# Projections of the first two blocks issued piece by piece of x, their weights loaded ahead of it

## What was changed

Head 0's weights for q and k are loaded ahead of block 0 of x, and block 1 of x comes in four pieces as well. For steps 0 and 1 a new function, `pe_first`, issues the matmuls of ga, q and k for each channel group as its piece arrives. In step 0 the first zero matmuls are 34 in place of 14, with 4 in place of 8 between pieces; the gate results ga and a go to `O` and the values v to `X`, outside the ring. In step 1 the state update of step 0 moves behind the gate projection, ga of block 2 moves from before r to behind the first half of v, and the gate projection of step 2 behind the output; ga of the sample tokens moves behind both halves of r. ScalarE's and VectorE's programs follow the new order.

```diff
@@ -378,11 +378,9 @@
 
     def pool_program(e):
 
-        for j in range(4):
-            e.dma_start(out=xT[:, 2 * j:2 * j + 2, 0:BLK],
-                        in_=xb_d[0, :, j * 1024:(j + 1) * 1024].rearrange("p (c t) -> p c t", c=2)).then_inc(
-                ld_x0[j].s, ld_x0[j].up(by=16))
-        for j in (1, 0, 2):
+        pool_weights(e, 0, 1)
+        pool_pieces(e, 0)
+        for j in (0, 2):
             pool_weights(e, 0, j)
         e.memset(ident_f[:], 1.0).then_inc(const_pool.s, const_pool.up("i1"))
         e.memset(U4[:], 1.0).then_inc(const_pool.s, const_pool.up("u1"))
@@ -397,7 +395,8 @@
                         base=0, channel_multiplier=-1).then_inc(const_pool.s, const_pool.up("U4"))
         e.wait_ge(const_pool.s, const_pool.at("m1"))
         e.memset(msk[:, :, 0:1], 0.0).then_inc(const_pool.s, const_pool.up("msk"))
-        for b in range(1, 4):
+        pool_pieces(e, 1)
+        for b in range(2, 4):
             e.dma_start(out=xT[:, :, b * BLK:(b + 1) * BLK],
                         in_=xb_d[b].rearrange("p (c t) -> p c t", c=8)).then_inc(ld_x[b].s, ld_x[b].up(by=16))
         pool_ebl(e, steps[0], 0)
@@ -474,6 +473,12 @@
             e.wait_ge(norm_act.s, norm_act.at(ti, "x"))
             e.tensor_tensor(y[0:m, YD:D], y[0:m, YD:D], lnb[0:m, YD:D], op=ALU.add).then_inc(y_pool.s, y_pool.up(ti))
 
+    def pool_pieces(e, b):
+        for j in range(4):
+            e.dma_start(out=xT[:, 2 * j:2 * j + 2, b * BLK:(b + 1) * BLK],
+                        in_=xb_d[b, :, j * 1024:(j + 1) * 1024].rearrange("p (c t) -> p c t", c=2)).then_inc(
+                ld_xp[b][j].s, ld_xp[b][j].up(by=16))
+
     def pool_t1(e, p):
         for j in range(2):
             e.wait_ge(rstd_act.s, rstd_act.at(p.s, "r"))
@@ -535,16 +540,9 @@
     def pe_program(e):
 
         e.wait_ge(const_dve.s, const_dve.at("zero"))
-        pe_zeros(e, 14)
-        bank = pe_bank(e, ("ga", 0), ga_act, 0)
+        pe_zeros(e, 34)
         e.wait_ge(const_dve.s, const_dve.at("wga"))
-        for c in range(8):
-            if c % 2 == 0:
-                e.wait_ge(ld_x0[c // 2].s, ld_x0[c // 2].at())
-            mm = e.matmul(bank[0:16, :], lhsT=wga[:, c, :], rhs=xT[:, c, 0:BLK], start=(c == 0), stop=(c == 7))
-            if c % 2 == 1 and c < 7:
-                pe_zeros(e, 8)
-        mm.then_inc(fill_done.s, fill_done.up("ga", 0))
+        pe_first(e, steps[0])
         e.wait_ge(const_dve.s, const_dve.at("wlr"))
         pe_a(e, steps[0])
         pe_zeros(e, 8)
@@ -565,37 +563,64 @@
             e.matmul(X[:, 0:512], lhsT=ATb[0][:, 0, :], rhs=ATb[0][:].rearrange("p c t -> p (c t)"), start=True,
                      stop=True)
 
+    def pe_first(e, st):
+
+        s, b = st.s, st.b
+        if b == 0:
+            bank_of["ga", 0] = O[:, 0:512]
+            pe_wait_weights(e, st, st.wq)
+        else:
+            pe_bank(e, ("ga", b), ga_act, b)
+        pe_bank(e, ("q", s, 0), qe_dve, s, 0)
+        pe_bank(e, ("k", s, 0), ke_dve, s, 0)
+        for c in range(8):
+            if c % 2 == 0:
+                e.wait_ge(ld_xp[b][c // 2].s, ld_xp[b][c // 2].at())
+            x = xT[:, c, b * BLK:(b + 1) * BLK]
+            mg = e.matmul(bank_of["ga", b][0:16, :], lhsT=wga[:, c, :], rhs=x, start=(c == 0), stop=(c == 7))
+            if c == 7:
+                mg.then_inc(fill_done.s, fill_done.up("ga", b))
+            for name, base in (("q", st.wq), ("k", st.wk)):
+                mm = e.matmul(bank_of[name, s, 0], lhsT=wu[0][:, base + c * 128:base + (c + 1) * 128], rhs=x,
+                              start=(c == 0), stop=(c == 7))
+                if c == 7:
+                    mm.then_inc(fill_done.s, fill_done.up(name, s, 0))
+            if b == 0 and c % 2 == 1 and c < 7:
+                pe_zeros(e, 4)
+
     def pe_gla(e, st, p):
         s = st.s
         if s == 1:
 
             pe_mm1(e, p, 0)
-            pe_update(e, p, 0)
-            e.wait_ge(ld_x[1].s, ld_x[1].at())
-            pe_ga(e, 1)
-        pe_fm(e, st, "q", 0)
-        if s == 1:
+            pe_first(e, st)
             pe_a(e, st)
-        elif p is not None:
+        elif s > 1:
+            pe_fm(e, st, "q", 0)
             pe_mm1(e, p, 0)
-        pe_fm(e, st, "k", 0)
-        pe_early(e, s)
-        if st.u == 0 and 0 < st.b < 3:
-            e.wait_ge(ld_x[st.b + 1].s, ld_x[st.b + 1].at())
-            pe_ga(e, st.b + 1)
-        if s > 1:
+            pe_fm(e, st, "k", 0)
+            pe_early(e, s)
+        if s == 2:
+            e.wait_ge(ld_x[3].s, ld_x[3].at())
+            pe_ga(e, 3)
+        if p is not None:
             pe_update(e, p, 0)
         pe_fm(e, st, "r", 0)
+        pe_fm(e, st, "r", 1)
         if s == 0:
             e.wait_ge(s_dve.s, s_dve.at("xs"))
             pe_ga(e, 4)
-        pe_fm(e, st, "r", 1)
-        if 0 < s and s + 1 < 16:
+        if 1 < s and s + 1 < 16:
             pe_a(e, steps[s + 1])
         pe_mid(e, s)
         pe_v(e, st, 0)
+        if s == 1:
+            e.wait_ge(ld_x[2].s, ld_x[2].at())
+            pe_ga(e, 2)
         if p is not None:
             pe_output(e, p, 0)
+        if s == 1:
+            pe_a(e, steps[2])
         pe_v(e, st, 1)
         pe_late(e, s)
         if p is not None:
@@ -636,7 +661,10 @@
 
     def pe_a(e, st):
 
-        bank = pe_bank(e, ("a", st.s), gate_act, st.s, 0, "x")
+        if st.s == 0:
+            bank = bank_of["a", 0] = O[:, 512:1024]
+        else:
+            bank = pe_bank(e, ("a", st.s), gate_act, st.s, 0, "x")
         e.wait_ge(ga_act.s, ga_act.at(st.b))
         e.matmul(bank, lhsT=wlr[:, st.u * 128:(st.u + 1) * 128], rhs=gaT[:, st.t0:st.t0 + BLK], start=True,
                  stop=True).then_inc(fill_done.s, fill_done.up("a", st.s))
@@ -671,7 +699,10 @@
 
         if i == 0:
             pe_wait_weights(e, st, st.wv)
-        bank = pe_bank(e, ("v", st.s, i), v_dve, st.s, i)
+        if st.s == 0:
+            bank = bank_of["v", 0, i] = X[:, i * 512:(i + 1) * 512]
+        else:
+            bank = pe_bank(e, ("v", st.s, i), v_dve, st.s, i)
         for j in range(2):
             for c in range(8):
                 t0 = st.t0 + (2 * i + j) * 128
@@ -914,18 +945,18 @@
             st = steps[s]
             p = steps[s - 1] if s > 0 else None
             if st.gla:
-                if st.u == 0 and 0 < st.b < 3:
-                    act_ga(e, st.b + 1)
+                if s == 2:
+                    act_ga(e, 3)
 
                 for j in range(2):
                     act_silu_r(e, st, j)
-                    if s == 0 and j == 0:
-                        act_ga(e, 4)
+                if s == 0:
+                    act_ga(e, 4)
                 act_sample_first(e, s)
 
                 e.activation(out=warm[:, 2 * s:2 * s + 1], in_=one_t[:], func=AF.Exp).then_inc(warm_act.s, warm_act.up(s, "exp"))
-                if s == 0:
-                    act_ga(e, 1)
+                if s < 2:
+                    act_ga(e, s + 1)
                 if s + 1 < 16:
                     act_gla_gate(e, steps[s + 1], p)
                 elif p is not None:
@@ -1208,11 +1239,13 @@
                 if s > 1:
                     dve_state(e, p, 0)
                 dve_mid(e, s)
-                if 0 < s and s + 1 < 16:
+                if 1 < s and s + 1 < 16:
                     dve_scan(e, steps[s + 1], 0)
                 dve_small(e, s)
                 dve_v(e, st, 0)
                 dve_v(e, st, 1)
+                if s == 1:
+                    dve_scan(e, steps[2], 0)
                 dve_late(e, s)
             else:
                 dve_v(e, st, 0)
```

More of the change, by code:

```diff
@@ L228, in build_program @@
     ld_x = [sig(f"ld_x{b}") for b in range(5)]
-    ld_x0 = [sig(f"ld_x0_{j}") for j in range(4)]
+    ld_xp = [[sig(f"ld_x{b}_{j}") for j in range(4)] for b in range(2)]
     ld_w = [[sig(f"ld_w{i}_{j}") for j in range(4)] for i in range(2)]
```

## What the kernel has to compute

```python
h = jnp.einsum('btd,de->bte', x, w_in)          # all projections of x
gq, gk, gv, gr, ga, hq, hf, hi, hr, mg_a, mg_b = jnp.split(h, SPLIT_POINTS, axis=-1)
a_logit = jnp.einsum('btr,rk->btk', ga, w_gate_lr) + b_gate_lr
log_alpha = jax.nn.log_sigmoid(a_logit) / GLA_TAU
o_a, s_gla_new = _chunk_gated_linear(q, k, v, log_alpha, s_gla)   # 4 heads of 128 x 256
o_a = _head_rmsnorm(o_a, gla_norm_g) * jax.nn.silu(gr)
...  # the same for the HGRN branch (8 heads), then merge, output projection, LayerNorm
```

## The kernel as it stood

| what | value |
|---|---|
| median of 3 runs | 858.96 us (857.31 to 860.2) |
| the profiled execution's own time | 860.1 us |
| its span on the slowest core | 858.2 us (cores: 853.4 to 858.2) |
| TensorE busy | 818.9 us, 95% |
| VectorE, ScalarE, GpSimd busy | 56%, 53%, 39% |
| granted TensorE clock, slowest core | 0.988 |
| share of the chain that ended last on TensorE | 80% |

### Profiler output for the unedited kernel

The page is one execution under the profiler, slowest core; times in us unless marked ns, Lnnn a source line. Parts: engine busy times, 40 slices in busy tenths (PEclk is TensorE's granted clock), DMA queues, the critical chain, the costliest instruction groups (busy, mean ns, idle before and its releaser), DMA issues.

```text
span 858.2 us, 18019 instructions; the slowest of 8 cores (853.4 to 858.2 us)
## 1 busy us (share of the span) xinstructions
PE 818.9 (95%) x5762; PEld 474.1 (55%) x5762; DVE 484.1 (56%) x958; ACT 456.6 (53%) x752; POOL 330.7 (39%) x365
## 2 busy tenths in 40 slices
PE   7999999999999999999999999899999999999993
PEld 2446565656566565556655656455555555555441
DVE  1346667666666678767767866833212122214997
ACT  2367476666566687668668677714111111113664
POOL 4033444444444456454445554623212221111333
PEclk9999999999999999999999999999999999999997
DMA  8972633625544525452732653251518220113633
GB/s 123 159 138 81 142 106 101 147 87 137 116 126 94 115 83 100 105 100 87 159 96 62 122 126 85 83 105 55 116 28 147 50 47 12 42 50 105 273 142 126
DMA packets 52330, 89.66 MB, mean 104 GB/s; under 512 B 29344, under 2 KB 34912, under 8 KB 51088
## 3 DMA queue, kind: packets, MB, share of 16 engines
q1 hardware_dynamic: 42704, 59.16, 22.6%
q0 software_dynamic: 9536, 29.36, 21.5%
HBM read 85.18 MB, written 26.28 MB: 130 GB/s over the span
## 4 chain that ended last, share of the span: by engine, by line
PE 80%; DVE 8%; issue 5%; DMA 3%; ACT 2%; DVEq 0%; POOLq 0%; SPq 0%; POOL 0%; ACTq 0%
PE R L666 28%; PE R L884 25%; PE R L678 13%; DVE xt L1435 2%; PE X L708 2%; PE O L723 2%; PE O L728 1%; DVE P L1285 1%; DMA kd<-keT 1%; PE O L900 1%; DVE S L1366 1%; DVE yt L1461 1%; PE R L692 1%; DMA xT<-xb 1%; DVE keT L1236 1%
## 5 line engine op out<-in xcount | busy, mean ns | idle before, releaser
L666 PE MATMUL R<-xT,wu 128*128 128x512 bf16 x1280 | 295.1, 382 | 1.3 <-DVE QI L1248 1.3
L666 PEld LDWEIGHTS R<-xT,wu 128*128 128x128 bf16 x1280 | 122.6, 98 | 137.9 <-issue 7.0
L678 PE MATMUL R<-wu,xT 128*128 128x256 bf16 x1024 | 121.9, 272 | 2.0 <-DVE S L1366 0.7
L480 POOL TENSOR_TENSOR G<-G,rst 128x512 f32<-128x512 f32 x64 | 87.2, 1380 | 94.5 <-ACT rst L1075 94.5
L884 PE MATMUL R<-xT,wu 128*128 128x413 bf16 (+1 forms) x640 | 120.8, 341 | 1.8 <-DVE S L1366 1.4
L884 PE MATMUL R<-onT,wu 128*128 128x413 bf16 (+1 forms) x640 | 118.7, 338 | 0.0
L457 POOL TENSOR_TENSOR mT<-m,thb 128x413 bf16<-128x413 f32 (+1 forms) x40 | 42.2, 1055 | 172.4 <-DVE thb L1424 172.4
L678 PEld LDWEIGHTS R<-wu,xT 128*128 128x128 bf16 x1024 | 97.3, 98 | 20.3 <-issue 7.3
L1420 DVE SCALAR_TENSOR_TENSOR m<-tha,R 128x413 f32<-128x413 bf16 (+1 forms) x40 | 23.4, 586 | 143.2 <-PE R L884 143.2
L1148 ACT ACTIVATE tha<-R 128x413 bf16<-128x413 f32 (+1 forms) x40 | 20.7, 518 | 145.7 <-PE R L884 145.7
L503 POOL TENSOR_TENSOR Sbf<-P,EbL 128x512 bf16<-128x512 f32 x64 | 65.8, 1036 | 68.5 <-DVE P L1285 65.1
(11 more groups left out here) (150 smaller groups left out, 1111.6 us busy)
## 6 DMA issues: line engine op xcount, KB each, us to landing
S<-s SPq DMA_DIRECT2D x32, 512.0 KB, 3.6
s<-S SPq DMA_DIRECT2D x32, 512.0 KB, 3.2
wu<-wh POOLq DMA_DIRECT2D x16, 512.0 KB, 7.4
wu<-fw POOLq DMA_DIRECT2D x8, 1024.0 KB, 9.8
xt<-xtok SPq DMA_DIRECT2D x16, 512.0 KB, 7.3
y<-yt SPq DMA_DIRECT2D x16, 512.0 KB, 2.6
wu<-wg POOLq DMA_DIRECT2D x12, 512.0 KB, 11.0
xT<-xb POOLq DMA_DIRECT2D x3, 1024.0 KB, 28.9
```

What stands on the lines that cost most here:

```text
L480: e.tensor_tensor(G[p.w2][:, j, :], G[p.w2][:, j, :], rst[:, 0 if p.gla else j, :], op=ALU.mult).then_inc(t1_pool.s, t1_pool.up(p.s, j))
L666: mm = e.matmul(bank, lhsT=wu[st.slot][:, col:col + 128], rhs=xT[:, c, st.t0:st.t0 + BLK], start=(c == 0), stop=(c == 7))
L678: mm = e.matmul(bank[:, j * 256:(j + 1) * 256], lhsT=xT[:, c, t0:t0 + 128], rhs=wu[st.slot][:, st.wv + c * 256:st.wv + (c + 1) * 256], sta ...
```

## Timing with the edit

Change in run time: +0.85%.

| what | before | after |
|---|---|---|
| median | 859.58 us (6 runs) | 865.34 us (6 runs, 864.2 to 869.83) |
| ratio of after to before | | 1.0085, 95% interval 1.0059 to 1.0111 |
| the profiled execution's own time | 860.1 us | 869.83 us |
| span of its slowest core (all cores) | 858.2 us (853.4 to 858.2) | 868.1 us (858.5 to 868.1) |
| TensorE busy on that core | 818.9 us, 95% | 826.4 us, 95% |

The change made the kernel slower by 0.6 to 1.1%. The ratio leaves disturbed runs out, so it is not the quotient of the two medians.

The account below looks back on a forecast made before the run. TensorE, 95% busy and hardly waiting from step 2, bounds the kernel, so the first 55 us decide: step 0 gains 0.6 us, ScalarE gives it back, step 1 is nearly even; sum about +0.3, so 859.2 us, range 856.3 to 862.0.

Parts of the forecast that it names:

- the first piece: Step 0: the first piece of x lands at some 12.5 to 13 us against 8.7, behind 512 KB of weights.
- the way to slower that it named: Step 0: weights delay x more, its first piece landing at about 15 us, which makes 862; slower overall had chance 0.19.
- the wait for the transposed keys: Step 1: TensorE's wait of 1.83 us for the transposed keys goes; about 0.6 us for the gate's copy replaces it.
- the wait for QI: Step 1: TensorE's wait of 1.35 us for QI grows to about 3, since q's bank is still taken.
- the sum of step 0: Step 0 up to r on TensorE: r begins at 22.9 us against about 23.5, 0.6 us gained.
- the time of the four pieces: Step 0: ten matmuls of 0.22 us for each of three pieces, six for the last, 7.8 us, to 20.4.
- ScalarE's give-back: Step 0: the sample's gate copy stands behind both Silus, so the sample projections start about 0.7 us later than before.
- nearly even: Step 1: the keys' wait of 1.83 us goes, about 0.6 us for the gate's copy comes, QI's grows to about 3.

## Afterwards

### Why the prediction was wrong

It forecast 859.2 us and no measurable change; the kernel took 865.34 us, 0.85% more than before, outside the range given.

**The main cause.** Two independent costs make up the loss. The weights of q and k ahead of x make the first piece land 4.6 us later (first gate matmul at 12.62 against 8.04 on the mean of the cores); the kernel before with that load order alone took 862.43 us, about 3.6 us more. What the changed order gains behind the landing does not make up for it: the scores of step 0 begin 3.3 us late. And in step 1 TensorE waits 3.28 us for the PSUM bank of q, and six of the eight cores run at half clock there (1.7 us on the mean): with step 0 put back as before, the loss was 3.5 us (862.24 us), and with q and k of step 1 moved to two banks outside the ring as well it was gone (858.66 us, ratio to before 0.9996). Each edit alone gave a little over 3 us.

**What held.** The forecast put the first piece at 12.5 to 13 us, since 512 KB stood ahead of it (12.62 measured); the way to slower that it named, a landing at about 15, did not happen. It said that the wait for the transposed keys would go, and that the wait for QI would grow to about 3 us (3.28). The chain behind that wait: the gate projection has nothing but the state update and the first half of r to cover it, and VectorE does the state update ahead of the scan (core 1, timeline of VectorE):

```profile
43.78 1.65 DVE L1318 SCALAR_TENSOR_TENSOR P<-P,EbL,X 128x256 f32<-128x256 f32 x3
45.46 1.23 DVE L1324 TENSOR_TENSOR_SCAN g<-msk,g 128x512 f32<-128x512 bf16 x1
47.52 0.69 DVE L1281 SCALAR_TENSOR_TENSOR QI<-R,Eb 128x512 bf16<-128x512 f32 x1 [0.83 <-ACT Eb L1075]
```

**Step that failed first: the sum of step 0, "0.6 us gained".** By the forecast the matmuls of r in step 0 begin at 22.9 us in place of 23.5. On the mean of the cores they began at 25.05 in place of 23.27, 1.8 us later. The term that was mis-sized is the time of the four pieces, put at 7.8 us, at 0.22 us for every matmul (36 of them are 7.9). They took 9.7 us (12.50 to about 22.2 on core 2), because a triple of ga, q and k costs 0.85 us and not 0.66: with the matmuls grouped by weights, the stretch from the first gate matmul to the gate projection took 9.1 us in place of 10.4 on the mean of the cores, 8.6 in place of 9.75 on the quickest. The gaps between the pieces were also less free than they look. On core 5 of the kernel before, the one that the forecast used, two gate matmuls and eight zero matmuls filled 2.36 us (14.12 to 16.48) without a wait; with six real and four zero matmuls a piece takes 2.57 us. Following the pieces did hide something: from the first gate matmul to r the changed kernel takes 12.4 us, the kernel with the load order alone 14.4, a gain of 2.0 us out of the 3.65 us of q and k. Against a landing 4.6 us later that is too little. Reading one core added a little to the miss: its r began at 23.51, the mean at 23.27.

**ScalarE's give-back was sized about right.** From r 0.6 us earlier to sample projections 0.7 us later, the forecast let step 0 lose 1.3 us. Measured it is 1.1 us (r 1.8 us later, the sample projections 2.9 us later, 30.13 against 27.22), and the row ahead of the sample projections shows where: TensorE waits 1.18 us for the sample's gate copy, which now stands behind both Silus. So the sample projections missed by 2.2 us because the sum before them did.

**Step 1 as "nearly even" was wrong.** The waits alone are nearly even: before 1.98 for the keys (mean), 1.34 for QI and 0.74 for a small cast, 4.1 us; after 0.29, 3.28 and 0.7 to 0.9, 4.3 us. What was missing are the two things that are not waits: ga, q and k in turn, 6.8 us where grouped they take 5.4, and the half clock at the long wait, 1.7 us on the mean of the cores. With the 0.2 us of waits they make 3.3 us; less the 0.4 us of half clock that two cores had in step 1 before (1.68 us each), that is 2.9 us, against the 2.7 us by which step 1 grew. The half clock was not in the forecast at all, although the kernel before shows the same thing on cores 2 and 7, at the keys' wait. Grouping alone, with the long wait and the half clock left, shortened step 1 by 1.8 us (24.66 in place of 26.45 us), though its time (864.95 us) cannot be told from the changed kernel's; moving the banks alone, with the order left, shortened it by 3.5 us (22.94 us).

**What stays open.** With the order of step 1 alone put back, the gain was 1.5 us (863.86 us, with an interval of 862.2 to 866.6), not the 3 expected. The wait for the keys was longer than before (2.70 us against 1.98), and six cores ran step 0's v at half clock, where two did in the changed kernel. The half clock in v does not explain the small gain by itself: with q and k of step 1 in other banks five cores had it too, and the gain was 3.2 us. Step 0 is the same code in these three kernels, so that the number of cores that fell there differed without a change of it; what decides it was not tried. Nor was VectorE's order, the state update ahead of the scan, changed by itself.

### What to carry to other kernels

Here 512 KB put first delayed what stood behind it in the queue by 4.6 us; what such a load lets one hide must be compared with that delay and with what paces the gap now, since a gap filled with dummy work is not free time. When work moves earlier, look at what it used to cover: here k and a gate projection had covered the gate chain, and a ring of four banks turned their absence into a wait at the fourth fill. Price a long wait of TensorE with the half clock that can come with it (1.7 us on the mean here), and read delays from all cores, not from the slowest one.

### What the runs showed of the hardware

A change between the 16-column weights of ga and the 128-column weights of q and k costs about 0.1 us: ga to q takes 0.32 us (36.38 to 36.70), q, k and back to ga 0.53 us, where matmuls of one kind of weights start 0.22 us apart. Eight groups in turn took 6.8 us, grouped by weights 5.4 us. The Trainium skill, "TensorE: Matmul & The Clock Gate", section "Step-by-step: what each phase is for", says that the next weights load while this matmul runs. The traces agree for k's weights, which follow q's of the same width, and not at a change of width (core 2 of the changed kernel, timeline of the weight loads):

```profile
36.69 0.11 PEld L584 LDWEIGHTS R<-xT,wu 128*128 128x128 bf16 x2 [0.23 <-issue]
37.23 0.09 PEld L580 LDWEIGHTS R<-xT,wga 128*16 128x16 bf16 x1 [0.42 <-issue]
```

The loads for q and k both lie between 36.69 and 36.80, so that k's is done 0.1 us ahead of its matmul at 36.92. The load for q starts at 36.69 and its matmul at 36.70, the load for ga at 37.23 and its matmul at 37.23: neither is ahead of its matmul. Why the load waits there the trace does not show.

The same wait of TensorE can end with or without a fall to half clock. At the 3.28 us wait six cores fell and two did not; on core 1, which did not, the eight matmuls took 1.89 us in place of 2.37 (timeline):

```profile
48.36 1.89 PE L694 MATMUL R<-xT,wu 128*128 128x512 bf16 x8 [3.28 <-DVE QI L1281]
50.08 1.91 PE L709 MATMUL R<-wu,xT 128*128 128x256 bf16 x16
```

Much later it happens again, in code that the change does not touch: at 363 us TensorE waits 1.6 us for a cast, in the kernel before as in the changed ones. Core 3 of the kernel before kept its clock there (first line), core 3 of the kernel with both edits did not (second; windows of each, columns as above):

```profile
360.00:380.00 20.00, 18.34 (x141) 10.94 (x140) 14.75 (x34) 14.11 (x23) 10.28 (x11) 1.00 0.41 93
```

```profile
360.00:380.00 20.00, 18.32 (x129) 10.56 (x128) 13.16 (x31) 13.47 (x21) 9.24 (x10) 0.91 0.47 93
```

From 340 to 420 us none of the eight cores lost clock in the kernel before, four did with both edits and four after the change, 1.8 us each. On the mean of the cores that is 0.9 us, as much as the kernel with both edits was ahead at the scores of step 1 (55.59 against 56.51); it ended level. The Trainium skill, same page, section "HAM oscillation — how this bites in real kernels", says that waits between bursts of matmuls throttle TensorE again so that the next burst starts cold. The traces agree that the clock falls at such waits (granted clock 0.89 and 0.91 over the stretches above), and add that a wait of one length does it on some cores and not on others. The burst need not start cold, though. On core 2 of the changed kernel the wait ended at 48.62, and the clock fell more than 1 us later (windows of that core):

```profile
48.00:49.00 1.00, 0.39 (x2) 0.22 (x3) 1.00 (x3) 0.98 (x2) 0.74 (x2) 1.00 0.88 176
49.00:50.00 1.00, 1.00 (x6) 0.46 (x5) 1.00 (x2) 0.99 (x3) 1.00 (x2) 0.94 1.30 180
50.00:51.00 1.00, 1.00 (x5) 0.39 (x4) 0.96 (x2) 0.18 (x1) 0.85 (x1) 0.50 0.71 127
```

On cores 3 and 7, which lost twice as much, it fell while TensorE still waited (0.62 and 0.63 from 48 to 49 us; the wait ended at 49.51).
